# Turning unnormalised rows and applying the RMS factor behind the product, in a two-layer hybrid decoder trunk

**Trace summary.** The page is one execution under the profiler, slowest core; times in us unless marked ns, Lnnn a source line. Parts: engine busy times, 40 slices in busy tenths (PEclk is TensorE's granted clock), DMA queues, the critical chain, the costliest instruction groups (busy, mean ns, idle before and its releaser), DMA issues.

```text
span 1424.0 us, 17323 instructions
## 1 busy us (share of the span) xinstructions
PE 1194.4 (84%) x6798; PEld 694.9 (49%) x6798; DVE 453.4 (32%) x1033; ACT 301.0 (21%) x893; POOL 243.2 (17%) x215
## 2 busy tenths in 40 slices
PE   4999988796976998888669999788969589988882
PEld 2555555564434554444345556455644255544441
DVE  1021238663144222111240211577431432211123
ACT  2111046673010000000020101466710100000000
POOL 2010001602002222221120110033010022322210
PEclk9999999898986999999979999888989789999997
DMA  7221400026075999999742150000540859999995
GB/s 225 88 89 50 97 1 1 1 119 266 0 275 146 378 374 391 388 385 398 286 144 89 62 121 8 1 1 1 218 166 0 324 206 389 383 384 392 389 381 194
DMA packets 84318, 278.11 MB, mean 195 GB/s; under 512 B 20095, under 2 KB 42623, under 8 KB 66572
## 3 DMA queue, kind: packets, MB, share of 16 engines
q1 hardware_dynamic: 71628, 251.21, 47.6%
q0 software_dynamic: 11456, 21.58, 4.7%
q10 hardware_dynamic: 1152, 4.19, 0.7%
HBM read 271.12 MB, written 23.11 MB: 207 GB/s over the span
## 4 chain that ended last, share of the span: by engine, by line
PE 62%; DMA 17%; SPq 7%; DVE 7%; issue 3%; ACT 1%; POOL 1%; ACTq 0%; POOLq 0%; DVEq 0%
PE ps L588 20%; DMA arena<-in_moe_w_up 15%; PE ps L819 9%; PE ps L771 8%; SPq L466 6%; PE ps L687 4%; PE ps L720 3%; PE ps L831 3%; PE ps L705 3%; PE ps L560 3%; PE ps L811 2%; DMA arena<-expert_out 1%; DVE arena L1284 1%; SPq L455 1%; PE ps L782 1%
## 5 line engine op out<-in xcount | busy, mean ns | idle before, releaser
L819 PE MATMUL ps<-arena,hT 128*64 128x256 f32 x2048 | 277.6, 406 | 51.3 <-DMA arena<-in_moe_w_up 49.5
L588 PE MATMUL ps<-arena,hT 128*128 128x384 f32 (+1 forms) x896 | 293.6, 488 | 0.0
L588 PEld LDWEIGHTS ps<-arena,hT 128*128 128x128 f32 x896 | 171.0, 193 | 113.6 <-issue 3.0
L819 PEld LDWEIGHTS ps<-arena,hT 128*64 128x64 f32 x2048 | 139.1, 142 | 159.7 <-DMA arena<-in_moe_w_up 78.1
L890 ACT ACTIVATE arena<-ps 128x256 f32<-128x256 f32 (+5 forms) x274 | 106.9, 438 | 266.6 <-PE ps L588 185.9
L890 ACT ACTIVATE sq<-ps 128x128 f32<-128x128 f32 (+1 forms) x130 | 36.6, 282 | 508.4 <-PE ps L825 278.6
L1520 POOL TENSOR_TENSOR rs<-ss,neghalf 128x1 f32<-128x1 f32 (+6 forms) x26 | 45.1, 1736 | 511.7 <-DVE ss L1111 511.6
L1470 DVE TENSOR_TENSOR hT<-ps,g_ffn 128x512 f32<-128x512 f32 x66 | 45.6, 691 | 258.5 <-PE ps L811 258.5
L1580 POOL DMA_INDIRECT expert_out<-sq,to_row x64 | 64.9, 1013 | 361.5 <-DVE sq L1481 314.2
L831 PE MATMUL ps<-arena,sq 128*64 128x512 f32 x512 | 121.1, 594 | 0.9 <-ACT sq L890 0.9
L771 PE MATMUL ps<-arena,hT 128*128 128x512 f32 x256 | 110.3, 593 | 1.8 <-ACT hT L890 1.8
(11 more groups left out here) (214 smaller groups left out, 1038.6 us busy)
## 6 DMA issues: line engine op xcount, KB each, us to landing
arena<-in_moe_w_gate SPq DMA_DIRECT2D x64, 1024.0 KB, 22.1
arena<-in_moe_w_up SPq DMA_DIRECT2D x64, 1024.0 KB, 26.6
arena<-in_moe_w_down SPq DMA_DIRECT2D x64, 1024.0 KB, 25.7
arena<-in_w_in SPq DMA_DIRECT2D x12, 1536.0 KB, 6.8
arena<-in_w_out SPq DMA_DIRECT2D x2, 4096.0 KB, 13.6
arena<-expert_out SPq DMA_DIRECT2D x8, 1024.0 KB, 8.2
arena<-in_nsa_cmp_w SPq DMA_DIRECT2D x4, 1024.0 KB, 14.7
expert_in<-arena ACTq DMA_DIRECT2D x8, 512.0 KB, 12.8
```

The lines of the kernel that those rows point to most:

```text
L588: ins = mm(ps[:, t, 0:n], hTc[:, k, t * P:(t + 1) * P], win[c % 2][:, k, 0:n], start=k == 0, stop=k == KC - 1)
L819: ins = mm(ps[c * S:(c + 1) * S, 2 + s % 2, 0:FH].rearrange("p (g f) -> p g f", g=2), xeT[s % 2][:, k, :], ring_gu[s % NRING][:, :, k, c * ...
```

**Old kernel.**

| | before |
|---|---|
| median of 3 runs | 1430.45 us |
| profiled execution | 1425.81 us, span 1424.0 us |
| TensorE busy | 1194.4 us, 84% |
| VectorE busy | 453.4 us, 32% |
| ScalarE busy | 301.0 us, 21% |
| GpSimd busy | 243.2 us, 17% |
| chain that ended last | TensorE 62%, DMA 17%, DMA queue of SyncE 7%, VectorE 7% |
| of it `w_in` matmuls (L588) | 20% |
| of it `w_out` matmuls (L771) | 8% |
| square of one tile with its sum, ScalarE | 1.06 us and 0.19 us for the read-out |
| power of one tile, GpSimd (L1520) | 0.55 to 1.53 us |

**Computes.**

```python
def rms_norm(x, g):
    y = x * lax.rsqrt(jnp.mean(x * x, axis=-1, keepdims=True) + EPS)
    return y * g
# each layer
x = x + mixer(rms_norm(x, attn_norm), ...)   # proj = h @ w_in ... return o @ w_out
h = rms_norm(x, ffn_norm)
g_logits = h @ w_group + b_group             # 4 groups
e_logits = h @ w_expert + b_expert           # 32 experts
# group by argmax, top 2 of its 8 experts; per expert silu(h @ w_gate) * (h @ w_up) @ w_down
```

**Patch.** Rows of x are turned as they are. The factor `rsx` of each row is applied when the projection's results leave PSUM, and to the router's logits. The logits are now made one tile at a time with the turned rows stationary, between the groups of `w_out` matmuls, which use three PSUM banks instead of four; the fourth holds the logits. ScalarE, no longer VectorE, writes the scaled rows for `expert_in`. Expert 5's weights no longer wait for the logits' product, only for the rows in memory.

```diff
@@ tensor: start of a layer
-  ...transpose(..., xoc[:, t, 4 * half + k::KC], ident)
+  ...transpose(..., x[:, t, 4 * half + k::KC], ident)
                 for t in range(NT):
-                    pe.wait_ge(s_["xn_rdy"], at("xn_rdy", t + 1))
+                    if l == 0:
+                        pe.wait_ge(x_in[t], 16)
+                    else:
+                        pe.wait_ge(s_["comb"], 2 * NT * (l - 1) + 2 * t + 2)
                     turn_tile(t, G_X)
@@ tensor: w_out and router
+                def route_logits(t):
+                    pe.wait_ge(s_["ev_act"], at("ev_act", G_H[0] + t + 1))
+                    pe.wait_ge(s_["ev_dve"], at("ev_dve", G_H[1] + t + 1))
+                    for k in range(KC):
+                        ins = mm(ps[:, 3, t * NR:(t + 1) * NR], hTc[:, k, t * P:(t + 1) * P], w_rt[:, k, :], start=k == 0, stop=k == KC - 1)
+                    return ins
                 for j in range(2 * NT):
-                    if j >= 4:
-                        pe.wait_ge(s_["wo_ev"], at("wo_ev", j - 3))
+                    if j >= 3:
+                        pe.wait_ge(s_["wo_ev"], at("wo_ev", j - 2))
                     for k in range(KC):
-                        ins = mm(ps[:, j % 4, :], ...)
+                        ins = mm(ps[:, j % 3, :], ...)
                     after(ins, "wo_mm")
-                pe.wait_ge(s_["xn_rdy"], at("xn_rdy", 2 * NT))
-                for k in range(KC + 2):
-                    if k < KC:
-                        transposes([xoc[:, t, k::KC] for t in range(NT)], P, G_H[k % 2] + k // 2, k % 2, step=k // 2)
-                    if k >= 2:
-                        ...
-                        ins = mm(ps[LROWS[j % 2], j % 2, :], w_rt[:, j, :], hTc[:, j, :], start=j < 2, stop=j >= KC - 2)
-                ...
-                pe.wait_ge(s_["lgT_ev"], at("lgT_ev", 2))
-                for i in range(2):
-                    for t in range(NT):
-                        ins = nc.tensor.transpose(ps[:, 2 + i, t * NR:(t + 1) * NR], sq[LROWS[i], t * P:(t + 1) * P], ...)
-                after(ins, "lg_mm")
+                    if j >= 2 and j % 2 == 0:
+                        pe.wait_ge(s_["wo_ev"], at("wo_ev", j))
+                        turn_tile(j // 2 - 1, G_H)
+                    if j >= 3 and j % 2:
+                        route_logits(j // 2 - 1)
+                pe.wait_ge(s_["wo_ev"], at("wo_ev", 2 * NT))
+                turn_tile(NT - 1, G_H)
+                after(route_logits(NT - 1), "lg_mm")
@@ scalar
-  A(proj[...], ps[...], ACT.Identity)
+  A(proj[...], ps[...], ACT.Identity, scale=rsx[:, t:t + 1])
                 for t in range(NT):
                     act.wait_ge(s_["wo_ev"], at("wo_ev", 2 * t + 2))
                     after(sum_x(t, xo), "sum_x2")
+                    take_tile(t, G_H, g_ffn)
+                    act.wait_ge(s_["rs_rdy"], at("rs_rdy", R_X2 + t))
+                    after(A(xoc[:, t, :], x[:, t, :], ACT.Identity, scale=rsx[:, t:t + 1]), "xn_rdy")
+                    act.wait_ge(s_["xn_rdy"], at("xn_rdy", t + 1))
                     after(act.dma_start(xn_rows[t * P:(t + 1) * P, :], xoc[:, t, :]), "xn_out", 16)
@@ vector: start of a layer
                 mean_x(0)
-                old(2)
-                norm_x(0)
-                mean_x(1)
                 dve.wait_ge(params_pre, ALL_PARAMS * l + ALL_PARAMS)
                 take_tile(0, G_X, g_attn)
+                old(2)
+                mean_x(1)
+                take_tile(1, G_X, g_attn)
                 old(3)
-                norm_x(1)
                 mean_x(2)
-                take_tile(1, G_X, g_attn)
-                norm_x(2)
+                take_tile(2, G_X, g_attn)
                 mean_x(3)
-                take_tile(2, G_X, g_attn)
-                norm_x(3)
                 take_tile(3, G_X, g_attn)
@@ vector: projection evictions, w_out and router
-  V.tensor_copy(proj[...], ps[...])
+  V.tensor_scalar(proj[...], ps[...], rsx[:, t:t + 1], None, ALU.mult)
                 for j in range(2 * NT):
                     dve.wait_ge(s_["wo_mm"], at("wo_mm", j + 1))
-                    after(V.tensor_tensor(xs, xs, ps[:, j % 4, :], ALU.add), "wo_ev")
-                    ...
+                    after(V.tensor_tensor(xs, xs, ps[:, j % 3, :], ALU.add), "wo_ev")
+                    if j >= 2 and j % 2 == 0:
+                        mean_x2(j // 2 - 1)
+                        take_tile(j // 2 - 1, G_H, g_ffn)
+                take_tile(NT - 1, G_H, g_ffn)
+                mean_x2(NT - 1)
                 dve.wait_ge(s_["lg_mm"], at("lg_mm", 1))
-                link(V.tensor_tensor(lg[:, :, :], part[0], bc(rbias...), ALU.add))
-                link(V.tensor_tensor(lg[:, :, :], lg[:, :, :], part[1], ALU.add))
+                dve.wait_ge(s_["rs_rdy"], at("rs_rdy", R_X2 + NT - 1))
+                link(V.tensor_tensor(lg[:, :, :], raw, bc(rsx[:, :].unsqueeze(2), [P, NT, NR]), ALU.mult))
+                link(V.tensor_tensor(lg[:, :, :], lg[:, :, :], bc(rbias[:, :].unsqueeze(1), [P, NT, NR]), ALU.add))
@@ gpsimd: the power is taken for each tile by itself
-                rsqrt(R_X2, rs[:, 0:NT - 1], ss[:, 0:NT - 1], P, NT - 1)
-                rsqrt(R_X2 + 1, rs[:, NT - 1:NT], ss[:, NT - 1:NT], P, 1)
+                for t in range(NT):
+                    rsqrt(R_X2 + t, rsx[:, t:t + 1], ss[:, t:t + 1], P, 1)
@@ sync: weights of expert 5
-                sp.wait_ge(s_["lgT_mm"], at("lgT_mm", 2))
                 sp.wait_ge(s_["xn_out"], at("xn_out", 16 * NT))
```

More of the change, by code:

```diff
@@ L144, in build @@
         rbias, w_rt = sb("rbias", [P, 36]), sb("w_rt", [P, KC, 36])
-        ss, rs = sb("ss", [P, 64]), sb("rs", [P, 64])
+        ss, rs, rsx = sb("ss", [P, 64]), sb("rs", [P, 64]), sb("rsx", [P, NT])
         gates = sb("gates", [P, NT, 12])
@@ L164, in build @@
         overf = sb("overf", [1, 16])
-        LROWS = [slice(64 * i, 64 * i + NR) for i in range(2)]
         rt = sq[:, 1024:1024 + 10 * NT * NE].rearrange("p (a t e) -> p a t e", a=10, t=NT)
@@ L237, in build @@
                      "cmp_mm cmp_ev cmph_mm cmph_ev cmp_out cmp_n cmpT_mm cmpT_ev dqk_rdy dsq_rdy sq_used scores logits probs_sm sig probs_sb "
-                     "probT probT_ev pv oT_rdy oT_mm head_out esink_rdy o_rdy wo_mm wo_ev lgT_mm lgT_ev lg_mm rt_in rt_exp assign pos_mm slots_rdy over_rdy "
+                     "probT probT_ev pv oT_rdy oT_mm head_out esink_rdy o_rdy wo_mm wo_ev lg_mm rt_in rt_exp assign pos_mm slots_rdy over_rdy "
                      "xn_out tiles_rdy idx_mm y_free xeT_mm xeT_ev gu_mm silu_rdy a_rdy aT_mm aT_ev dn_mm y_dve "
@@ L254, in build @@
         TOTAL.update(
-            params_late=48, win_a=48, win_b=32, og_rdy=1, sum_x=4, sum_x2=4, w1_in=32, wout_in=16, sum_rdy=7, ms_rdy=15, rs_rdy=15,
-            xn_rdy=8, tr_act=21, tr_dve=20, ev_act=21, ev_dve=20, pj_mm=28, pj_ev_act=14, pj_ev_dve=14, norms_rdy=5, up_mm=4, up_ev_act=4,
+            params_late=48, win_a=48, win_b=32, og_rdy=1, sum_x=4, sum_x2=4, w1_in=32, wout_in=16, sum_rdy=7, ms_rdy=17, rs_rdy=17,
+            xn_rdy=4, tr_act=21, tr_dve=20, ev_act=21, ev_dve=20, pj_mm=28, pj_ev_act=14, pj_ev_dve=14, norms_rdy=5, up_mm=4, up_ev_act=4,
             up_ev_dve=4, cmp_mm=1, cmp_ev=1, cmph_mm=1, cmph_ev=1, cmp_out=1, cmp_n=1, cmpT_mm=1, cmpT_ev=1, dqk_rdy=1, dsq_rdy=2,
             sq_used=4, scores=90, logits=74, probs_sm=66, sig=16, probs_sb=16, probT=81, probT_ev=81, pv=42, oT_rdy=12, oT_mm=12, head_out=12,
-            esink_rdy=2, o_rdy=1, wo_mm=8, wo_ev=8, lgT_mm=2, lgT_ev=2, lg_mm=1, rt_in=2, rt_exp=2, assign=1, pos_mm=1, slots_rdy=1,
-            over_rdy=1, xn_out=64, tiles_rdy=1, idx_mm=1, y_free=31, xeT_mm=33, xeT_ev=33, gu_mm=32, silu_rdy=32, a_rdy=32, aT_mm=32,
-            aT_ev=32, dn_mm=32, y_dve=32, comb=8
+            esink_rdy=2, o_rdy=1, wo_mm=8, wo_ev=8, lg_mm=1, rt_in=2, rt_exp=2, assign=1, pos_mm=1, slots_rdy=1, over_rdy=1, xn_out=64,
+            tiles_rdy=1, idx_mm=1, y_free=31, xeT_mm=33, xeT_ev=33, gu_mm=32, silu_rdy=32, a_rdy=32, aT_mm=32, aT_ev=32, dn_mm=32,
+            y_dve=32, comb=8
         )
@@ L578, in turn_tile @@
                         for k in range(4):
-                            ins = nc.tensor.transpose(ps[:, 4 + 2 * (t % 2) + half, k * P:(k + 1) * P], xoc[:, t, 4 * half + k::KC], ident)
+                            ins = nc.tensor.transpose(ps[:, 4 + 2 * (t % 2) + half, k * P:(k + 1) * P], x[:, t, 4 * half + k::KC], ident)
                         after(ins, tr)
@@ L770, in _ @@
                     for k in range(KC):
-                        ins = mm(ps[:, j % 4, :], hTc[:, k, j // 2 * P:(j // 2 + 1) * P], w_o[:, k, j % 2 * 512:(j % 2 + 1) * 512], start=k == 0, stop=k == KC - 1)
+                        ins = mm(ps[:, j % 3, :], hTc[:, k, j // 2 * P:(j // 2 + 1) * P], w_o[:, k, j % 2 * 512:(j % 2 + 1) * 512], start=k == 0, stop=k == KC - 1)
                     after(ins, "wo_mm")
-                pe.wait_ge(s_["xn_rdy"], at("xn_rdy", 2 * NT))
```

(58 more changed lines are left out.)

**Outcome.** Faster: a run takes 1.5% less time than it did.

The changed kernel takes 1405.27 us (median of 4 runs, 1402.45 to 1407.0) where the kernel before, over the same comparison, took 1429.12 us (4 runs, 1422.86 to 1431.6): ratio 0.9851, 95% interval 0.9826 to 0.9877, so faster.

A forecast was written before the change was run, and what follows sets the result against it. The prediction took TensorE to set the time where the change acts. Its gains, 7.7 (second layer's start) + 1 (first layer's start) + 2 x 2.7 (router) = 14.1 us, gave 1416 us, range 1409 to 1423.

The forecast's parts named there:

- Second layer's start: From tile 1's addition to layer 2's first projection: only a square and an eviction left before it, 7.7 us earlier.
- First layer's start: Layer 1's first projection: begins near 26.1 instead of 28.01 us, counted as 1 us because TensorE is slow there at first.
- The router part: End of w_out to the logits' first VectorE step: 18.1 - 9.5 - 5.4 = 3.2 us gained a layer.
- a collision: Weights of experts 2, 3 and 5 start 9.5 us later; their tail may meet the first gathers, 0.5 us a layer off.
- the work between: Between w_out matmuls: three tiles' eight transposes at 1.05 us each and sixteen logits loads at 2.1 us each, 9.5 us.
- The 5.4 us behind: After w_out: addition 0.7, turning 1.05, eviction 1.14, logits 2.1, hand-overs 0.4 us; the last tile's normalisation hides behind that.
- The risk named for the other side: Router: inserted transposes and weight loads at half speed, losing 7.6 us a layer against 8.7 won, 1437 us; slower 0.02.

**Why the prediction had the side right and the size wrong.**

The main cause of the gain is that TensorE no longer waits for a tile's normalisation (square, mean, power and scaling), at the second layer's start and behind `w_out` in both layers; behind `w_out` it then also keeps its clock. With only the starts changed the kernel took 1418.5 us, with only the router part changed 1414.2 us, with both 1405.1 us, against 1424.7 us before. By the traces this is 8 us at the second layer's start and 5.0 us in each layer between the first `w_out` matmul and the first of the experts (99.3 to 94.2 us), 18 us in all; by the ratios of the two kernels with one part each it is 7 and 11.

**Second layer's start, forecast 7.7 us: right, in mechanism and size.** The forecast left only a square and an eviction between tile 1's addition and the first projection. Turning the raw row did take the power, the scaling and two further additions out of the path: it was 10.2 us and is 2.3 us.

**First layer's start, forecast 1 us: nothing in this pair of traces.** The forecast was a projection that starts 1.9 us earlier, of which a slow beginning takes part. It did begin 1.6 us earlier (26.39 instead of 28.01 us), but after 4.6 us in which TensorE did nothing, and its granted clock was 0.51 until 32.1. Sixteen matmuls took 8.16 us instead of 6.42, and both kernels end the first tile at 34.5 us. The forecast allowed for a slow beginning but not for its being longer than before. In other traces with the same start the sixteen took between 6.99 and 8.35 us, so this term moves by a microsecond from trace to trace.

**The router part, forecast 3.2 us a layer less 0.5 for a collision: this is the step that failed.** The forecast added up what the logits cost between `w_out` matmuls (9.5 us) and behind them (5.4 us) and took both from the 18.1 us that passed before. It measured 5.0 us. The term that was mis-sized is the work between: the forecast charged every weight load 0.13 us by itself, so 9.5 us for the turning and product of three tiles; between the wide `w_out` matmuls at a granted clock of 1.00 it was 0.88 and 1.70 us a tile, 7.7 us. The 5.4 us behind came out at 5.3, but by luck, as two errors cancel: the last addition (0.7 us) is no wait, since the product of tile 2 covers it, and the last product took 2.9 us instead of 2.1, because the clock had gone down to 0.64. Together it is 13.1 us from where `w_out` used to end to the first router step, instead of the 14.9 of the forecast and the 18.1 of before. The other 0.5 us were for expert 5's weights meeting the first gather of rows for the experts, and that did not come: on the chain of waits the gather took 3.41 us, before 3.46.

**What of the router's 5.0 us comes from what.** One kernel left the product behind `w_out`, with the router weights stationary and 512 columns moving as before, and turned raw rows; the product reached VectorE 13.9 us after `w_out` instead of 18.1, and the kernel took 1408.5 us. That is 4.2 us without any interleaving: 2.8 us of wait, 1.4 us because the clock stayed at 1.00 where it had been about 0.6 for the first 4 us. The new form and place of the product bring the last 0.8 us. (The kernel with the wide product gets only 3.5 of its 4.2 us, as it needs two more steps of VectorE of 0.3 us each, which neither the kernel before nor the change has.)

**What the interleaving is for.** The narrow product (turned rows stationary, 36 columns moving) cannot simply stand behind `w_out`: there the kernel took 1418.9 us, because TensorE's clock fell to 0.50 after a wait of 1.2 us and stayed there for 14 us in which TensorE was busy without a pause (19.1 us to the first router step, a narrow product in 3.4 us instead of 1.7). Between `w_out` matmuls it does not fall. Whether the clock would have held without that wait is open. The Trainium skill, "TensorE: Matmul & The Clock Gate", Part 1, says that the lower level is the default and that TensorE's activity releases the upper one. The clock's return in the kernel before, 4 us after a wait of 3.57 us, agrees with that; the 14 busy us at 0.50 do not fit that sentence by itself, and for this kernel the measurement decides.

**The risk named for the other side** was that the inserted work would run at half speed, 17 us between the `w_out` matmuls and 9 us behind, for 1437 us. Its own sum is loose: twice the 9.5 us would be 19, and 17 + 9 - 18.1 is 7.9 and not 7.6 us. Of the inserted work only the last product ran partly at half speed, 2.9 us long. The kernel with all of it behind `w_out` shows that the risk was real: there a tile turned and multiplied took about 5 us instead of 2.6.

**The range** (1409 to 1423) rested on the 1430 us of the runs before. With 18 us in the place of 14.1 the same sum gives 1412.5 us, inside the range, so the router step, with the 1 us that the first start did not give taken off, explains 3.9 of the 11 us by which the forecast missed. The other 7 us lie in the kernel that it starts from: its medians were 1430.5, 1429.1, 1424.7 and 1424.5 us, and from 1424.7 the 18 us lead to 1406.7, where 1405.1 was measured. Why the kernel before differs from one comparison to the next is not shown. The two traces differ by 3.8 us outside the three stages. 1.6 us of it are the earlier first projection, 1.5 us the two expert stages, 0.3 us the end, and 0.4 us the stretches from first projection to first `w_out` of both layers together (641.3 and 640.9 us). A single such stretch takes 317.4 to 323.3 us in seven traces of six kernels. In the second layer the two kernels with the router as before have 323 us and the five others 317.4 to 319.2; in the first layer there is no such order (318.4 and 322.1 us against 319.3 to 322.8). These traces do not say whether the change has a part in that.

**What to carry to other kernels.**

A row factor that commutes with a matmul belongs behind it wherever TensorE would wait for it; price the wait together with the slow clock that can follow it (here 2.8 us of wait behind `w_out` cost 4.2). In this kernel small matmuls and transposes were cheapest between large ones: turning a tile took 0.88 us and its narrow product 1.70 us there, twice that in a row of their own once the clock had fallen. An earlier start after an idle stretch can be worth nothing, as the first layer shows: the projection began 1.6 us earlier and its first tile ended no earlier.

**What the runs showed of the hardware that was not expected.**

- With all four tiles turned and multiplied by the router weights behind `w_out`, TensorE was busy for 11.87 of 11.87 us and was granted 0.50. Before that it had done 16 transposes of 128 columns at 1.00, waited 1.2 us, and gone on with products with 36 columns moving and more transposes. With 512 columns moving in every other group, at the same place and with the same DMA load, it was granted 1.00, with no wait above 0.79 us; and in the kernel before it came back to 1.00 within about 4 us of such work after a wait of 3.57 us. Which property of the instructions matters, and what the 1.2 us of wait did, was not tried further.
- A weight load of 128 x 128 took about 0.11 us in a row at the upper level (16 of the narrow product in 1.70 us), 0.22 us at the lower (32 in 6.95 us).
- At the first layer's start of the kernel before, the projection's weight loads stood 0.64 us apart and then half as far, while the granted clock of the profile was 1.00 throughout. The time of the instructions and the clock column are to be read together.
